# Output projections of the third mixer from split weights and inputs, on one Trainium2 core

### Which function is being tuned?

```python
n = rmsnorm(h, g_mix)
proj = n @ w_in                       # 1536 hyena, 2*1024 RG-LRU, 2*1024 gates
y_hy = (fft_long_conv(v * x1, k_full, skip) * x0) @ hy_out      # 512 -> 1024
y_rg = ((h_f + h_b) * gelu(rg_g)) @ rg_out                      # 1024 -> 1024
merged = sigmoid(gl[:D] + b) * y_hy + sigmoid(gl[D:] + b) * y_rg
h = h + merged @ w_out
h = h + peer(rmsnorm(h, g_ffn), wq, keys, u_tab, v_tab)
```

### What does the change do?

`rg_out`, `hy_out` and `w_out2` join `SPLIT`. Their 20 blocks get a high part by ACT and a low part by POOL in the three `mix_w_parts` buffers. Their inputs are split too: the RG-LRU output (`yrp`), the hyena output (`yhp`) and the merged rows (`mgp`), the high part by ACT, the low part by DVE. Mix tiles 8 to 15 and 28 to 43 (gelu and gates) are computed for the 256 latents instead of 272 columns. Some buffers move. The three loads that POOL issues keep their place, except that the one of the keys waits for the merged rows.

```diff
+def mix_cols(m):
+    return slice(META if 8 <= m < 16 or m >= 28 else 0, LT)
...
-            pe.wait_ge(yr_ready, 1)
-            rg = view(HFW0, RC, LT)[:, :, META:LT]
-            project("rg_out", 8, rg, L, until=4)
+            pe.wait_ge(yr_split, 1)
+            rg_out(0, 4)
...
-            pe.wait_ge(hyena_done, 1)
-            yh = view(N0, HC, LT)
-            packed("hy_out", DC, HC, lambda m, k: yh[:, k, META:LT], L)
-            pe.wait_ge(merged, 1)
-            project_and_sum("w_out2", MG, L, 5)
+            hy_out()
+            w_out2_first()
+            for j in range(2, DC):
+                w_out2_tile(j)
...
+            def w_out2_first():
+                wb = [split_block(ORD["w_out2"] + j, None, mwp) for j in range(2)]
+                o = [bank_of(TILE["w_out2"] + j) for j in range(2)]
+                for k in range(DC):
+                    pe.wait_ge(mg_split, k + 1)
...
 # ScalarE
-            split2(38, 44)
+            split2(38, 41)
+            act.wait_ge(yr_ready, 1)
+            act.activation(yrp[:, 0], view(HFW0, RC, LT)[:, :, META:LT], ACT.Copy).then_inc(yr_hi, 1)
+            split2(41, 44)
...
+            for m in range(DC):
+                if m % 2 == 0:
+                    high(*(("hy_out", 2 + m // 2) if m < 4 else ("w_out2", m // 2 - 2)), None, mwp)
+                act.wait_ge(merged, m + 1)
+                act.activation(mgp[:, 0, m, :], MG[:, m, :], ACT.Copy).then_inc(mg_hi, 1)
...
 # VectorE
             low_mix(42)
+            dve.wait_ge(yr_hi, 1)
+            tt_(yrp[:, 1], HFW[:, :, META:LT], yrp[:, 0].bitcast(F32), ALU.subtract).then_inc(yr_split, 1)
...
 # GpSimd
+            pool.wait_ge(w_lo, ORD["rg_out"])
+            for b in range(2):
+                low(b, "rg_out", mwp)
             pool.wait_ge(tile_ready, TILE["w_in2d"] + 10)
             pool.dma_start(view(ICOS0, 3 * LT), t["idft_cos"][:, :]).then_inc(inverse_in, 16)
             pool.dma_start(view(ISIN0, 3 * LT), t["idft_sin"][:, :]).then_inc(inverse_in, 16)
-            pool.wait_ge(hyena_done, 1)
+            for b in range(2, 8):
+                low(b, "rg_out", mwp)
+            for b in range(4):
+                low(b, "hy_out", mwp)
+            for b in range(3):
+                low(b, "w_out2", mwp)
+            pool.wait_ge(merged, DC)
             pool.dma_start(view(KEYT0, 16 * KEYS), t["keysT"][:, :]).then_inc(keys_in, 16)
+            for b in range(3, 8):
+                low(b, "w_out2", mwp)
```

More of the change, by code:

```diff
@@ L69 @@
 SPLIT = ("ev_in", "ev_out", "ffn_gu0", "ffn_d0", "od_in", "ffn_gu1", "ffn_d1", "w_in2a", "w_in2b", "w_in2c", "w_in2d",
-         "wq", "peer0", "peer")
+         "rg_out", "hy_out", "w_out2", "wq", "peer0", "peer")
 ORD = {}
@@ L135 @@
 FSIN0 = 36992
-ICOS0 = 38144
-ISIN0 = 38960
+ICOS0 = 9792
+ISIN0 = 10608
+MG0 = 11424
+YRP0 = 3264
+YHP0 = 15232
+MGP0 = 17408
+YH0 = 21568
 U0 = 14144
@@ L977, in mix, with rg_out @@
                     mm.then_inc(tile_ready, 1)
+            def rg_out(a, b):
+                for j in range(a, b):
+                    wb = split_block(ORD["rg_out"] + j, None, mwp)
+                    o = bank_of(TILE["rg_out"] + j)
+                    for k in range(RC):
+                        for n, (hw, hx) in enumerate(TERMS):
+                            mm = pe.matmul(o[:, 0:L], wb[:, hw, k, :], yrp[:, hx, k, :],
+                                           start=(k == 0 and n == 0), stop=(k == RC - 1 and n == 2))
+                            if k == 0 and n == 0:
+                                mm.then_inc(parts_begun, 1)
+                    mm.then_inc(tile_ready, 1)
@@ new lines, in w_out2_tile @@
+            def w_out2_tile(j):
+                wb = split_block(ORD["w_out2"] + j, None, mwp)
+                o = bank_of(TILE["w_out2"] + j)
+                for k in range(DC):
+                    for n, (hw, hx) in enumerate(TERMS):
+                        mm = pe.matmul(o[:, 0:L], wb[:, hw, k, :], mgp[:, hx, k, :],
+                                       start=(k == 0 and n == 0), stop=(k == DC - 1 and n == 2))
+                        if k == 0 and n == 0:
+                            mm.then_inc(parts_begun, 1)
+                mm.then_inc(tile_ready, 1)
@@ L1018, in _ @@
                 dft(n)
-            project("rg_out", 8, rg, L, start=4)
+            rg_out(4, 8)
             pe.wait_ge(inverse_in, 32)
@@ L1414, in split2 @@
                     elif j < 16:
[L1415 removed]
+                        last = act.activation(PR[:, 12 + j, cols], p, ACT.Gelu_apprx_tanh)
                     elif j < 28:
@@ L1493, in _ @@
                         dft_copy(n)
+                    high("rg_out", 3 + PARTS, None, mwp)
                 p = tile("rg_out", m)
                 act.activation(MG[:, m, :], p[:, 0:L], ACT.Copy).then_inc(tile_free, 1)
+                if m == 3:
+                    continue
+                if m + PARTS < DC:
+                    high("rg_out", m + PARTS, None, mwp)
+                elif m < DC - 1:
+                    high("hy_out", m + PARTS - DC, None, mwp)
+            YH = view(YH0, HC, LT)
+            for c in range(HC):
+                act.wait_ge(yh_full, c + 1)
+                act.activation(yhp[:, 0, c, :], YH[:, c, META:LT], ACT.Copy).then_inc(yh_hi, 1)
+            for m in range(DC):
[3 more added lines that the diff above has]
+                act.activation(mgp[:, 0, m, :], MG[:, m, :], ACT.Copy).then_inc(mg_hi, 1)
+            high("w_out2", 2, None, mwp)
             for c in range(DC):
+                if c + PARTS < DC:
+                    high("w_out2", c + PARTS, None, mwp)
                 if c == DC - 1:
```

118 lines of the change are left out of this document (80 added, 38 removed).

### Where does the old version spend its time?

How to read it: one execution, slowest core, us unless ns; L and a number is a source line. 1 busy time by engine, 2 the same in 40 slices (tenths; PEclk the granted TensorE clock), 3 DMA queues, 4 the chain that set the end, 5 groups by cost and what they waited for, 6 DMA issues and landing times.

```text
span 2251.4 us, 36550 instructions
## 1 busy us (share of the span) xinstructions
PE 2147.4 (95%) x13378; PEld 1826.7 (81%) x13378; DVE 1371.1 (61%) x2372; ACT 929.3 (41%) x1416; POOL 305.2 (14%) x325
## 2 busy tenths in 40 slices
PE   6999999999989999999999999997799999999998
PEld 3655788888877658999997689996688999999997
DVE  4436544443279454664777535998866666666666
ACT  4235422222253453444576204447634444444444
POOL 0023000000013120000000006787700000000000
PEclk9999999999999999999999999999999999999999
DMA  8266232232263464555543234550055555555553
GB/s 320 97 216 221 77 109 95 94 102 94 97 152 103 147 205 154 181 185 178 196 159 104 99 131 159 169 180 18 12 194 187 189 187 187 187 188 183 189 186 126
DMA packets 92851, 340.81 MB, mean 151 GB/s; under 512 B 10409, under 2 KB 10436, under 8 KB 92496
## 3 DMA queue, kind: packets, MB, share of 16 engines
q1 hardware_dynamic: 89280, 325.10, 43.2%
q0 software_dynamic: 3472, 14.35, 2.1%
HBM read 338.36 MB, written 1.05 MB: 151 GB/s over the span
## 4 chain that ended last, share of the span: by engine, by line
PE 86%; DVE 6%; ACT 3%; POOL 2%; issue 2%; DMA 1%; DVEq 0%; POOLq 0%; SPq 0%; ACTq 0%
PE banks L808 20%; PE banks L1146 15%; PE banks L1134 11%; PE banks L855 8%; PE banks L1071 6%; PE banks L973 4%; PE banks L554 3%; PE banks L733 2%; POOL tail_zone L2393 2%; PE banks L887 2%; PE banks L947 1%; PE banks L593 1%; DVE main_zone L1632 1%; PE banks L780 1%; PE banks L759 1%
## 5 line engine op out<-in xcount | busy, mean ns | idle before, releaser
L808 PE MATMUL banks<-act_parts,first_w_parts 128*128 128x512 f32 (+1 forms) x2592 | 476.6, 345 | 7.5 <-DVE act_parts L1635 5.4
L808 PEld LDWEIGHTS banks<-act_parts,first_w_parts 128*128 128x128 f32 x2592 | 410.4, 190 | 70.7 <-issue 8.3
L1146 PE MATMUL banks<-w_parts,a_parts 128*128 128x512 f32 x1536 | 367.5, 392 | 4.3 <-DVE a_parts L1635 3.2
L1635 DVE TENSOR_TENSOR first_w_parts<-weight_ring,first_w_parts 128x1024 fp32r<-128x1024 f32 x166 | 206.8, 1248 | 258.8 <-ACT first_w_parts L1307 258.8
L1146 PEld LDWEIGHTS banks<-w_parts,a_parts 128*128 128x128 f32 x1536 | 283.7, 189 | 60.3 <-issue 5.0
L1635 DVE TENSOR_TENSOR w_parts<-weight_ring,w_parts 128x1024 fp32r<-128x1024 f32 x219 | 267.3, 1221 | 90.1 <-ACT w_parts L1307 90.1
L1307 ACT ACTIVATE w_parts<-weight_ring 128x1024 fp32r<-128x1024 f32 x219 | 231.1, 1056 | 201.1 <-PE banks L1134 134.5
L1134 PEld LDWEIGHTS banks<-n_parts,w_parts 128*128 128x128 f32 x2184 | 273.9, 191 | 7.0
L1134 PE MATMUL banks<-n_parts,w_parts 128*128 128x256 f32 x2184 | 276.1, 283 | 0.0
L1307 ACT ACTIVATE first_w_parts<-weight_ring 128x1024 fp32r<-128x1024 f32 x166 | 174.7, 1057 | 232.6 <-PE banks L808 120.7
L855 PE MATMUL banks<-ffn_hidden_parts,first_w_parts 128*128 128x512 f32 (+1 forms) x1056 | 183.4, 336 | 0.0
(11 more groups left out here) (252 smaller groups left out, 2787.6 us busy)
## 6 DMA issues: line engine op xcount, KB each, us to landing
weight_ring<-in_stream SPq DMA_DIRECT2D x618, 512.0 KB, 3.4
main_zone<-in_rel_bias POOLq DMA_DIRECT2D x6, 512.0 KB, 12.1
main_zone<-in_decay POOLq DMA_DIRECT2D x1, 1536.0 KB, 9.7
main_zone<-in_xT POOLq DMA_DIRECT2D x1, 1024.0 KB, 11.4
main_zone<-in_ctxT POOLq DMA_DIRECT2D x1, 1024.0 KB, 15.9
tail_zone<-in_rel_bias POOLq DMA_DIRECT2D x2, 512.0 KB, 23.5
tail_zone<-in_keysT POOLq DMA_DIRECT2D x1, 1024.0 KB, 5.3
out<-main_zone SPq DMA_DIRECT2D x2, 512.0 KB, 2.6
```

The lines of the kernel that those rows point to most:

```text
L808: mm = pe.matmul(o[:, 0:w], wb[:, hw, k, :], fin[:, hx, k, 0:w], start=(k == 0 and n == 0), stop=(k == DC - 1 and n == 2))
L1146: mm = pe.matmul(acc[n][:, :], ap_[:, e % 3, ha, (n // 2) * P:(n // 2 + 1) * P], wp[(B + b) % PARTS][:, hw, (n % 2) * 512:(n % 2 + 1) * 51 ...
L1635: return dve.tensor_tensor(o, a, b, op)
```

### How long did it take before?

| what | value |
|---|---|
| median of 3 runs | 2254.27 us (2253.45 to 2257.06) |
| span of the profiled execution, first to last instruction | 2251.4 us |
| mean granted TensorE clock in it | 0.987 |
| PE busy | 2147.4 us, 95% |
| DVE busy | 1371.1 us, 61% |
| ACT busy | 929.3 us, 41% |
| POOL busy | 305.2 us, 14% |

### What was expected?

TensorE, busy for 95% of the span, was taken as the bound. Terms of +20.4 us, +18.4 with narrow tiles, plus 6 for the clock gave +24.4: span 2275.8, forecast 2278.5 us, range 2263 to 2289.

### What happened to the run time?

The kernel now needs 0.96% more time.

The changed kernel takes 2277.15 us (median of 4 runs, 2273.46 to 2278.71), the kernel before 2253.86 us (4 runs) on the same chip. The ratio is 1.0096, 95% interval 1.0084 to 1.0108, so 23 us slower; the forecast was 2278.5 us. The profiled execution took 2273.46 us with a span of 2271.7 us, and is itself the fastest of the four.

What follows compares the result with a forecast made beforehand.

Steps and rivals of the forecast that it cites:

- The mechanism: Beside rg_out and hy_out: VectorE instructions with only SBUF inputs and GpSimd's low parts exclude each other for a whole instruction.
- The rival in which `scalar_tensor_tensor` is not caught: First half of rg_out: the 24 run on, TensorE waits 0.5 to 5 us; about 2267 us, chance 12%.
- the one without blocking: Rival for all three projections: no mutual blocking that matters, -7.7 us with narrow tiles, 2246.6 us, chance 7%.
- The price of a low part: Each GpSimd low part beside VectorE's SBUF work costs VectorE between 0 and 2.38 us; 2.38 taken.
- Ahead of mix 43: TensorE waits 3.9 us for VectorE's later low part of block 43; rg_out starts 3.0 us later.
- Ahead of the transposes: After the first half of rg_out: six low parts delay vx, so TensorE waits 12.3 us.
- Ahead of the inverse transform: After the second half of rg_out: four low parts delay the spectrum, so TensorE waits 8.6 us.
- `hy_out` and the wait ahead of `w_out2`: Gaps between hy_out blocks 0.35, 1.0 and 1.75 us, together +3.1; wait ahead of w_out2 5.1 against 0.98, +4.1.
- The clock: Half clock behind the waits of 12.3, 8.6 and 5.1 us: each 0 to 2.7 us, 2 taken, +6.
- Split tiles: In the three projections: 2.88 us per split tile against 3.45 plain; the skill's three quarters estimate was not used.
- Narrow tiles: Mix tiles at 256 columns: 13 on the chain save about 0.16 us each, -2.0; tiles 28 to 32 give nothing.
- The sum: Mix 43 through w_out2: +20.4 us, +18.4 with narrow tiles, +24.4 with the clock; 2278.5 us forecast.

Runs made afterwards that it cites:

- e3: Changed kernel with VectorE making mix block 43's low part ahead of the rg output's low part, as in the kernel before; 2279.21 us.
- e1: Changed kernel with GpSimd filling the low parts of rg_out, hy_out and w_out2 by memset instead of subtraction, no operand read; 2244.96 us.
- e2: Changed kernel with GpSimd delaying low parts of rg_out blocks 4 to 7 until vx is ready and hy_out's until the spectrum is; 2265.93 us.
- e9: Changed kernel with all twenty low parts on VectorE and VectorE's order around them changed, four U chunks computed behind vx; 2248.12 us.
- e6: Kernel before with only w_out2 split and the narrow tiles; rg_out and hy_out stay plain; 2248.14 us, ratio 0.9947 to 0.9975.

### Why the forecast held, and which of its terms did not

- **The mechanism: shown.** DVE's instructions with only SBUF inputs and POOL's low parts shut each other out. The 24 `scalar_tensor_tensor` took 18.77 us beside low parts, 10.10 beside memsets and 10.09 beside nothing. The Trainium skill's rule for two SBUF inputs (SBUF — State Buffer, Who interferes with whom) covers the form that no row of before showed; the trace agrees, single ones took 2.64 to 2.70 us. The `tensor_scalar` of `U` and the cast of the earlier trace rows have only one tensor input, so they are no instance of the rule for two, although the prediction counted the cast as one; that they are caught is read from the rows (e3). The rival in which `scalar_tensor_tensor` is not caught falls, and the one without blocking is what e1 made, near its price.
- **The price of a low part: 2.38 us taken, 2.1 to 2.2 found** (2.13 over six, 2.2 over four, 2.1 by e2), 2.35 where the low parts run back to back beside `tensor_scalar` (e3). POOL sometimes waits too (2.52 and 2.63 us for 2.38).
- **Ahead of mix 43: 3.9 us forecast, 3.82 measured.** The stage without the clock is +2.8, forecast +3.0.
- **Ahead of the transposes: 12.3 forecast, 8.56 measured. This term was mis-sized.** 1.5 us are the smaller price of the low parts (14.3 us for six, 12.8 found), and about 2.4 are a step left out: PE itself came later, as the clock fell behind the wait at mix 43. The stage is +6.5 and not +10.4.
- **Ahead of the inverse transform: 8.6 forecast, 7.92 measured**; the stage +5.8, forecast +6.7.
- **`hy_out` and the wait ahead of `w_out2`:** the gaps between the blocks are 0.32, 0.29 and 1.05 us, forecast 0.35, 1.0 and 1.75; the wait 4.15, forecast 5.1. The stage is +3.5 and not +4.7; one of the two gaps that were to grow did not.
- **The clock: +6 forecast, 12.1 measured. This is the term that was wrong by a factor of two**, in number and in size. Four stretches were slow where three were counted (2.4 us at mix 43 behind a wait of 3.82 us; the forecast had put none there), and the fall behind the transposes cost 5.8 us, over the 2.7 us that had been set as its bound from one stretch of before. PE's own work behind that wait is transposes with pauses of 0.69 us and then `dft`, of which 4.4 us more went by at half clock.
- **Split tiles: right.** Four of `rg_out` take 1262.34 - 1250.88 = 11.46 us in e1, 2.87 each, as the row of before had it and not the three quarters of 3.45 of the prediction's estimate; and `w_out2` with its norm -3.45 us without the clock, forecast -3.6. **Narrow tiles:** -2.0 forecast, -2.7 in the traces up to mix 38, and tiles 28 to 32 gave nothing, as forecast (1171.09 to 1192.44 before, 21.35 us; 21.37 after).
- **The sum.** Without clock and narrow tiles +20.4 forecast and +13.7 measured; the clock +6 and +12.1. Two errors of 6 to 7 us with opposite signs met: that the time was only 1.4 us off is in good part luck, and the decomposition was off by much more. The errors are not independent, since 2.4 us of clock at mix 43 shortened the wait behind it by as much. The other three executions of the changed kernel had a lower mean clock than the profiled one (0.975 to 0.977 against 0.980) and took 2.3 to 5.3 us longer, so at the median the clock's term may be larger still; that is not shown stage by stage.

### What carries over to other kernels?

An engine that is idle is not free: before work moves to GpSimd, see whether VectorE has work on SBUF in the same stretch that something waits for, and if so price each GpSimd instruction as if VectorE stood still for its length (2.1 to 2.35 us here, against 1.1 when VectorE does it itself). Count a wait of TensorE of several us twice, once for itself and once for the clock behind it, which cost 1.5 to 8.7 us here behind waits of 2.54 us and more, and nothing once (3.30 us, e9). Where three edits are bundled, price them apart: the split of `w_out2` with the narrow tiles (e6) saved 8 us, and the bundle cost 23.
